# Memory attention with full-precision queries and probabilities-times-values in a fused decoder trunk

**Profile.** How to read it: one execution, slowest core, us unless ns; L and a number is a source line. 1 busy time by engine, 2 the same in 40 slices (tenths; PEclk the granted TensorE clock), 3 DMA queues, 4 the chain that set the end, 5 groups by cost and what they waited for, 6 DMA issues and landing times.

```text
span 584.8 us, 9374 instructions; the slowest of 8 cores (583.5 to 584.8 us)
## 1 busy us (share of the span) xinstructions
PE 570.6 (98%) x3700; PEld 497.9 (85%) x3700; DVE 467.4 (80%) x746; ACT 336.0 (57%) x425; POOL 30.8 (5%) x60
## 2 busy tenths in 40 slices
PE   8899999999999999999999999999899999999995
PEld 5899899999999999989988987887649987888884
DVE  3877697794994985939939987999877779999994
ACT  4878344634443534246244266879556668877774
POOL 2131100100100100100101010000000000000000
PEclk9999999999999999999999999999999999999998
DMA  8943546814703823326426779999999959999940
GB/s 227 322 101 104 171 145 163 254 61 128 243 21 113 262 61 99 120 72 184 144 73 182 222 221 329 315 343 330 326 315 324 328 168 330 333 339 318 330 167 36
DMA packets 34573, 121.64 MB, mean 208 GB/s; under 512 B 4753, under 2 KB 4913, under 8 KB 34514
## 3 DMA queue, kind: packets, MB, share of 16 engines
q1 hardware_dynamic: 32256, 116.93, 62.9%
q0 software_dynamic: 2128, 3.96, 2.4%
q10 hardware_dynamic: 146, 0.16, 0.1%
HBM read 120.36 MB, written 0.66 MB: 207 GB/s over the span
## 4 chain that ended last, share of the span: by engine, by line
PE 88%; DVE 6%; ACT 3%; issue 1%; DMA 1%; DVEq 0%; ACTq 0%
PE ps L455 26%; PE ps L711 19%; PE ps L422 16%; PE ps L439 7%; PE ps L514 5%; PE ps L436 4%; DVE w_lo L400 2%; PE ps L833 2%; PE ps L814 2%; PE ps L969 2%; PE ps L730 1%; DMA xin<-x 1%; ACT prob L499 1%; DVE xn L510 1%; PE ps L816 1%
## 5 line engine op out<-in xcount | busy, mean ns | idle before, releaser
L400 DVE TENSOR_TENSOR w_lo<-w_raw,w_hi 128x1024 fp32r<-128x1024 f32 x116 | 138.2, 1219 | 14.7 <-ACT w_hi L393 14.5
L393 ACT ACTIVATE w_hi<-w_raw 128x1024 fp32r<-128x1024 f32 (+1 forms) x117 | 119.5, 1050 | 24.8 <-PE ps L439 16.4
L711 PE MATMUL ps<-w_hi,h_b 128*128 128x256 f32 x384 | 69.8, 282 | 0.0
L439 PE MATMUL ps<-h_b,w_hi 128*128 128x260 f32 (+1 forms) x256 | 62.3, 320 | 0.0
L711 PEld LDWEIGHTS ps<-w_hi,h_b 128*128 128x128 f32 x384 | 59.5, 189 | 0.0
L455 PE MATMUL ps<-w_hi,n_t 128*128 128x512 f32 x176 | 57.7, 399 | 0.0
L711 PE MATMUL ps<-w_lo,h_b 128*128 128x256 f32 x192 | 53.9, 281 | 0.0
L524 DVE TENSOR_TENSOR kk<-ps,kk 128x1024 fp32r<-128x1024 f32 x8 | 9.7, 1219 | 45.8 <-ACT kk L521 45.8
L711 PE MATMUL ps<-w_hi,h_a 128*128 128x256 f32 x256 | 46.3, 282 | 0.0
L436 PE MATMUL ps<-h_b,w_lo 128*128 128x130 f32 (+1 forms) x256 | 43.8, 252 | 0.0
L422 PE MATMUL ps<-h_a,w_hi 128*128 128x512 f32 (+1 forms) x144 | 41.7, 374 | 0.8 <-ACT prob L1112 0.8
(11 more groups left out here) (252 smaller groups left out, 1267.5 us busy)
## 6 DMA issues: line engine op xcount, KB each, us to landing
w_raw<-wt SPq DMA_DIRECT2D x121, 512.0 KB, 6.5
raw_mid<-wt SPq DMA_DIRECT2D x36, 512.0 KB, 10.1
raw_more<-wt SPq DMA_DIRECT2D x28, 512.0 KB, 12.2
raw_early<-wt SPq DMA_DIRECT2D x13, 512.0 KB, 9.7
xin<-x SPq DMA_DIRECT2D x8, 512.0 KB, 12.0
raw_late<-wt SPq DMA_DIRECT2D x7, 512.0 KB, 10.5
raw_last<-wt SPq DMA_DIRECT2D x6, 512.0 KB, 10.4
row<-rows POOLq DMA_DIRECT2D x3, 512.0 KB, 9.3
```

What stands on the lines that cost most here:

```text
L393: act.activation(hi, source, ACT.Copy).then_inc(w_hi_done, 1)
L400: eng.tensor_tensor(lo, source, hi.bitcast(F32), ALU.subtract).then_inc(w_lo_p if by_pool(n) else w_lo_v, 1)
L439: last = pe.matmul(both, w[HI][:, block], moving(kd), start=(kd == 0), stop=(kd == KD - 1))
L711: last = pe.matmul(o, x(kd)[a], both_tiles(n, b, kd), start=(kd == 0 and a == b), stop=(kd == KD - 1 and a == LO))
```

**Timings so far.**

| what | value |
| --- | --- |
| median of the runs | 586.52 us |
| the profiled execution: its own time | 586.6 us |
| its span in the trace | 584.8 us |
| PE / DVE / ACT busy | 570.6 (98%) / 467.4 (80%) / 336.0 us (57%) |
| granted TensorE clock, mean of the core | 0.997 |
| share of PE in the chain that ended last | 88% |
| busy share of the DMA engines, 420 to 440 us / 440 to 446 us | 0.99 / 1.00 |
| busy share of the DMA engines, 472 to 480 us / 560 to 580 us | 0.48 / 0.13 |
| first query matmul / next keys' matmul after the queries | 445.99 / 453.24 us |

**Computes.**

```python
def memory_cross_attention(h, mem_n, w_xq, w_xkv, w_xo):
    B, T, _ = h.shape
    q = jnp.einsum("btd,de->bte", h, w_xq).reshape(B, T, X_HEADS, X_HEAD_DIM)
    kv = jnp.einsum("bmd,de->bme", mem_n, w_xkv)
    k, v = jnp.split(kv, 2, axis=-1)
    ...
    s = jnp.einsum("bthd,bmhd->bhtm", q, k).astype(jnp.float32) * (X_HEAD_DIM ** -0.5)
    p = jax.nn.softmax(s, axis=-1)
    o = jnp.einsum("bhtm,bmhd->bthd", p.astype(v.dtype), v).reshape(B, T, D_X)
    return jnp.einsum("btc,cd->btd", o, w_xo)
...
x = x + hybrid_mixer(rms_norm(x, mix_norm[l]), ...)                    # ends in merged @ w_o
x = x + memory_cross_attention(rms_norm(x, xattn_norm[l]), mem_n, ...)
x = x + swiglu_ffn(rms_norm(x, ffn_norm[l]), w_gate_up[l], w_down[l])
```

**Change tried.** XQ0..XQ3 become `whole` as well: they are left out of the list of split tiles, and the queries are made in fp32 from the raw tile and an unsplit copy `n_x` of the transposed activations. Probabilities and values are copied unsplit and multiplied in fp32. The first call of constant matmuls (`keep_warm(2)`) goes, and the second has a count of 2 in place of 3. No call of `splits.before` is moved.

```diff
 def whole(n):
 
-    return T_O <= n < T_O + KD
+    return T_O <= n < T_O + KD or T_XQ <= n < T_XQ + XH
...
-            pe.wait_ge(x1_lo, 2)
+            pe.wait_ge(x1_saved, 2)
             for h in range(XH):
-                two_part_products(pe, T_XQ + h, psum[1][:, 2 * h * P:2 * (h + 1) * P], lambda kd: n_t[:, kd, :, :], P)
+                n = T_XQ + h
+                pe.wait_ge(w_loaded[raw_slot(n)], 16 * RAW_USES[n])
+                for kd in range(KD):
+                    last = pe.matmul(query_bank(h // 2)[:, h % 2 * P:(h % 2 + 1) * P], raw(n)[:, kd * P:(kd + 1) * P],
+                                     n_x[:, kd, :], start=(kd == 0), stop=(kd == KD - 1))
+                last.then_inc(gemm_done, 1)
...
-            pe.wait_ge(xpt_lo, 2)
+            pe.wait_ge(xpt_ready, 2)
             for h in range(XH):
                 o = bank(psum[1], h // 2)[:, h % 2 * P:(h % 2 + 1) * P]
                 for b in range(MB):
                     if h == 0:
-                        keep_warm(2 + b, psum[3][:, 0:P])
-                        pe.wait_ge(vx_lo, b + 1)
-                    for a, p in PASSES:
-                        last = pe.matmul(o, v_x[:, b, a, h * XD:(h + 1) * XD], pt_x[:, p, h * MB + b, :],
-                                         start=(b == 0 and a == p), stop=(b == MB - 1 and a == LO))
+                        if b:
+                            keep_warm(2, psum[3][:, 0:P])
+                        pe.wait_ge(vx_ready, b + 1)
+                    last = pe.matmul(o, v_x[:, b, 0, h * XD:(h + 1) * XD], pt_x[:, 0, h * MB + b, :],
+                                     start=(b == 0), stop=(b == MB - 1))
...
+            def x1_save(i):
+                act.wait_ge(x1_trans, i + 1)
+                act.activation(n_x[:, 4 * i:4 * i + 4, :], by_block(psum[0], KD // 2, i * HALF), ACT.Copy).then_inc(x1_saved, 1)
+
...
             splits.before(T_OC + 7)
-            sum_hi(0, x1_trans, psum[0], x1_hi)
+            x1_save(0)
             splits.before(T_XK[0])
-            sum_hi(1, x1_trans, psum[0], x1_hi)
+            x1_save(1)
...
-                act.wait_ge(qx_ready, g + 1)
-                rounded(act, q_x[:, HI, heads(g), :], prob_x[:, heads(g), 0:P], qx_hi)
+                act.wait_ge(gemm_done, T_XQ + 2 * g + 2)
+                rounded(act, q_x[:, HI, heads(g), :], by_block(query_bank(g), 2), qx_hi)
...
             sum_half(1, T_O + 7, row_2, row_2_in, 1, 0, x1_ready)
-            sum_lo(0, x1_hi, psum[0], x1_lo)
             splits.before(T_XK[0])
-            sum_lo(1, x1_hi, psum[0], x1_lo)
...
-                v.wait_ge(gemm_done, T_XQ + 2 * g + 2)
-                both = bank(psum[1], g).rearrange("p (h s t) -> p h t s", h=2, s=2)
-                v.tensor_reduce(prob_x[:, heads(g), 0:P], both, AX.X, ALU.add).then_inc(qx_ready, 1)
...
-            for g in range(2):
-                v.wait_ge(xpt_hi, g + 1)
-                remainder(v, pt_x[:, LO, 4 * g:4 * g + 4, :], by_block(psum[3], 4, g * HALF),
-                          pt_x[:, HI, 4 * g:4 * g + 4, :], xpt_lo)
-            for b in range(MB):
-                v.wait_ge(vx_hi, b + 1)
-                remainder(v, v_x[:, b, LO, :], bank(psum[0], b), v_x[:, b, HI, :], vx_lo)
```

More of the change, by code:

```diff
@@ L262, in build @@
             o_x = sb("o_x", [P, 2, XH, P], R32, scope=s5)
-            v_x = sb("v_x", [P, MB, 2, XW], R32, scope=s5)
+            v_x = sb("v_x", [P, MB, 2, XW], scope=s5)
+            with ExitStack() as s12:
+                n_x = sb("n_x", [P, KD, P], scope=s12)
             n_t = sb("n_t", [P, KD, 2, P], R32, scope=s5)
@@ L276, in build @@
             k_x = sb("k_x", [P, XH, 2, N_MEM], R32, scope=s6)
-            pt_x = sb("pt_x", [P, 2, XH * MB, P], R32, scope=s6)
+            pt_x = sb("pt_x", [P, 2, XH * MB, P], scope=s6)
         with ExitStack() as s11:
@@ L334, in build @@
             "ac_ready", "au_summed", "au_ready", "a_step", "b_rows", "y_ready", "y_hi", "y_lo")
[L335 to L338, removed]
+        kx_hi, kx_lo, vx_ready, qx_hi, qx_lo, r_added = sems(
+            "kx_hi", "kx_lo", "vx_ready", "qx_hi", "qx_lo", "r_added")
+        xs_ready, xm_ready, xb_ready, xe_ready, xr_ready, xp_ready, xt_done, xpt_ready, xpv_done, ox_hi, ox_lo = sems(
+            "xs_ready", "xm_ready", "xb_ready", "xe_ready", "xr_ready", "xp_ready", "xt_done", "xpt_ready",
             "xpv_done", "ox_hi", "ox_lo")
-        x1_ready, x1_trans, x1_hi, x1_lo, x1_scaled, x2_ready, x2_trans, x2_hi, x2_lo = sems(
-            "x1_ready", "x1_trans", "x1_hi", "x1_lo", "x1_scaled", "x2_ready", "x2_trans", "x2_hi", "x2_lo")
+        x1_ready, x1_trans, x1_saved, x1_scaled, x2_ready, x2_trans, x2_hi, x2_lo = sems(
+            "x1_ready", "x1_trans", "x1_saved", "x1_scaled", "x2_ready", "x2_trans", "x2_hi", "x2_lo")
         xv_done, down_done, out_sq, out_part, out_gained = sems("xv_done", "down_done", "out_sq", "out_part", "out_gained")
@@ L568, in head_cols, with query_bank @@
             return slice(h * P, (h + 1) * P)
+        def query_bank(g):
+            return bank(psum[1], g)
         def memory_bank(b):
@@ L1322, in _ @@
                 act.wait_ge(xt_done, g + 1)
-                rounded(act, pt_x[:, HI, 4 * g:4 * g + 4, :], by_block(psum[3], 4, g * HALF), xpt_hi)
+                act.activation(pt_x[:, 0, 4 * g:4 * g + 4, :], by_block(psum[3], 4, g * HALF), ACT.Copy).then_inc(xpt_ready, 1)
             splits.before(T_XV + 3)
@@ L1326, in _ @@
                 act.wait_ge(*((gemm_done, T_XV + KD // 2) if b else (xv_done, 1)))
-                rounded(act, v_x[:, b, HI, :], bank(psum[0], b), vx_hi)
+                act.activation(v_x[:, b, 0, :], bank(psum[0], b), ACT.Copy).then_inc(vx_ready, 1)
             for g in range(2):
@@ L1688, in _ @@
                 splits.before(T_XQ + 2 * g + 1)
-                v.wait_ge(gemm_done, T_XQ + 2 * g + 2)
-                both = bank(psum[1], g).rearrange("p (h s t) -> p h t s", h=2, s=2)
-                v.tensor_reduce(prob_x[:, heads(g), 0:P], both, AX.X, ALU.add).then_inc(qx_ready, 1)
                 v.wait_ge(qx_hi, g + 1)
-                remainder(v, q_x[:, LO, heads(g), :], prob_x[:, heads(g), 0:P], q_x[:, HI, heads(g), :], qx_lo)
+                remainder(v, q_x[:, LO, heads(g), :], by_block(query_bank(g), 2), q_x[:, HI, heads(g), :], qx_lo)
                 splits.before(T_XK[2 * g + 1])
```

**Predicted.** TensorE was taken to bound the kernel where the change acts. The terms summed as 586.5 + 3.9 - 0.2 - 1.5 = 588.7 us; the forecast was 588.6 us, range 585.2 to 590.3, slower 0.72.

**Outcome.** The kernel now needs 1.1% more time.

The changed kernel takes 592.70 us (median of 4 runs, 592.36 to 593.29) against 586.35 us (4 runs, 585.84 to 586.60): ratio 1.0109, 95% interval 1.0096 to 1.0122. It is slower, as forecast, but by 6.35 us where 2.1 were forecast, and outside the range. The profiled execution took 593.29 us, its span 591.5 us.

The account below looks back on a forecast made before the run.

Parts of the forecast that it names:

- That XK2 would hold up the residual sum: Before O7: ScalarE's splits wait for XK2, so the residual add starts 4.1 us later and TensorE waits about as long.
- The second half of the sum: Behind XK3 and XV0, it comes near 446.5 us and fits behind the keys.
- That 3.9 us would be the whole loss: At the residual sum before O7: the wait for XK2 is the only loss entered, 3.9 us.
- That XK2 would take 13.4 us to land: XK2's raw slot is free at about 424.6 us; 13.4 us later, at 438.0, the tile has landed.
- the prediction's own way to the other side: XK2 and successors land some 4 us sooner, or the stall is absorbed; only gains remain: 584.8 us; faster had 0.12.
- That the new products would gain 1.7 us: On TensorE, fp32 query products gain 0.2 us; the stretch from last values product through probabilities times values gains 1.5 us.
- That the FFN would give nothing back: In the FFN, TensorE bounds and DMA has slack, so none of the lost time is recovered there.

Follow-up runs that it names:

- the second part of the change alone: The kernel before with probabilities and values unsplit and multiplied in fp32, constant matmuls reduced, query tiles still split: 585.10 us in the only execution at full clock.

**Why the prediction had the direction right and the size wrong.**

The main cause of the outcome: with the four query tiles out of the list of split tiles, the same calls of `splits.before` reach four tiles farther in the order of tiles, to the third key tile XK2 in place of the first query tile XQ0; XK2 has not landed yet. ScalarE, then VectorE, then TensorE wait for it before the last product of the mixer (O7), and on five of the eight cores TensorE comes back from that wait at half clock. On the slowest core the wait cost 4.75 us and the half clock 2.81 us more, against gains of some 1.6 us. With only those calls moved and all new products kept, the kernel took 584.45 us against 586.50 (ratio 0.9964), where the change as it was made took 592.70 against 586.35.

- **That XK2 would hold up the residual sum: right.** The prediction had ScalarE waiting for it before it splits, and TensorE idle some 4.1 us before O7. On the slowest core ScalarE waited 5.01 us and TensorE 4.84 us; the transposes of the sum came 4.75 us later than before, beside 0.75 us by which this core was already behind. (The prediction's sum has 3.9 us for this where its own working gives 4.1.) The second half of the sum, which it expected to fit behind the keys, did: its transposes followed the first keys without a gap. The kernel before with only a wait for this tile added took 592.06 us in one execution, against 586.07 and 587.57 in its neighbours.
- **That 3.9 us would be the whole loss: wrong, and this is the step that failed.** The prediction has no term for TensorE's clock, and gives no reason: it let the transposes, O7 and the first keys run at their old pace after the wait. On the slowest core they ran at a granted clock of 0.50 (1.2 GHz) from 443.2 to 449.0 us and took 2.81 us more: O7 3.41 us in place of 1.72, the first keys 3.47 in place of 2.81. With nothing changed but 22 constant matmuls put into the wait, the clock stayed at 1.00 and the kernel took 589.87 us where the change took 592.70, though the tile came no sooner. The Trainium skill, "TensorE: Matmul & The Clock Gate", section "HAM oscillation — how this bites in real kernels", describes just this: a wait for DMA leaves the array idle, and the next work starts at 1.2 GHz. The trace agrees, with 0.50 after 4.84 us idle.
- **That XK2 would take 13.4 us to land: right for the cores that set the time, not for all.** The figure was the median of two issues on one core. XK2's own landing took 13.2 to 14.4 us on the five cores that became slower, 13.8 us on the slowest of them, and 8.8 to 10.3 us on cores 0, 2 and 4. These three kept their clock and ended at 582.8 to 583.2 us, faster than before: for them the prediction's own way to the other side, a tile that lands some 4 us sooner, came true. The metric takes the worst of eight. The profile before had this spread already: the issue at the same place took 9.7 to 16.2 us over its cores. The Trainium skill, "HBM Reference", section "Specifications (TRN2)", says that the two cores of a pair share one domain's bandwidth. What the trace shows of it is only this: in three of the four pairs (cores 0 and 1, 2 and 3, 4 and 5) one core's tile landed sooner than the other's, though from 420 to 436 us the early cores moved 301, 327 and 306 GB/s and their neighbours 317, 313 and 318; why is not shown.
- **That the new products would gain 1.7 us: right.** Probabilities times values shrank from 3.98 to 2.55 us (1.5 forecast), the queries from 7.26 to 7.15 us (0.2 forecast). With the new products kept and only the calls of `splits.before` moved, these gains stand alone: 2.05 us between medians.
- **That the FFN would give nothing back: right.** From the end of probabilities times values to the end of the span pass 108.2 us after and 108.3 before. The transfers did lose time behind the wait (the DMA share was 0.19 at 443.2 to 449 us on the slowest core) and made it up later (0.99 at 462 to 480 us, against 0.66 before), and no engine of that core waited for a DMA after 450 us. How much of the lost time comes from the wait and how much from raw slots that are held until the query products are done is not separated; in the kernel before with only the wait added the share fell as well, to 0.17 at 440 to 444 us.

The sum as measured: 0.75 + 4.75 + 2.81 - 0.11 - 1.43 - 0.1 = 6.7 us between the two spans. The 0.75 us were there before the change acts, at the start of the first of the mixer's last products (423.67 against 422.92 us); nothing here shows a cause for them.

**What to carry to other kernels.**

Where work ahead is triggered by its place in a list ("six tiles ahead"), taking entries out of the list makes every unmoved trigger reach farther: write down which tile each call now reaches and when that tile can land at the earliest. Price a new wait of TensorE twice, once for itself and once for what follows if its clock falls (1.5 to 2.8 us here), and take the landing time core by core, for the latest core sets the time.

**What the hardware showed that was not expected.**

- On the slowest core the half clock cost more than half as much as the wait ahead of it (2.81 against 4.75 us). In the changed kernel's profile the cores that sat idle 0.86 and 1.35 us before the transposes kept 1.00, those that sat idle 4.27 to 5.42 us fell to 0.50, and their way from the transposes to the queries took 9.94 to 11.22 us, against 8.42 us with the clock kept up by constants. The longest idle time (5.42 us) had the shortest of these. In the kernel before with the added wait, one core fell after an idle time of 2.38 us and another kept 1.00 after 2.69 us: the length of the idle time alone does not say what happens.
- On one chip the clock fell to 0.81 for some 150 us: cores 0 and 1 from about 365 to 525 us in the changed kernel with the calls of `splits.before` moved, the six others from near 450 us to the end, falling within about 4 us of each other while their queries ran; in the profile with the second part of the change alone all cores kept 1.00. On another chip the same kernel ran at 0.997 to 0.999 in six runs. What sets off this level is open.
- An unsplit fp32 matmul of 128 columns took 0.223 us (7.14 us for 32), hardly less than the pair of split passes that it replaces in the queries (256 and 128 columns, 7.26 us for 32 pairs), and less than the three split passes of 0.12 us each (2.52 us for 21) that it replaces in probabilities times values.
